# Cache copies spread over four tiles of a projection stage, and attention heads placed in pairs

### What does this kernel compute?

```python
def hybrid_layer(x, c, k_buf, v_buf, ...):
    h = rmsnorm(x, norm1_g) * (1 + scale1) + shift1
    aq, ak, av, mqk, mv, mo, mi, mf = jnp.split(h @ w_in, SPLITS, axis=-1)
    aq, ak = rmsnorm(aq, q_norm_g), rmsnorm(ak, k_norm_g)
    # prompt: attention of 8 heads, hd 64, dilated patterns, relative bias
    # sample: the same over concat([k_buf, ak]), and the window is shifted:
    k_new = last_rows(k_all, buf_len)        # 2048 rows; 2040 are old cache rows
    v_new = last_rows(v_all, buf_len)
    qk, conv_new = short_conv(mqk, conv_buf, conv_w, conv_b)
    hA, C_new, n_new, m_new = mlstm(mq, mk, mv, ig, lf, C0, n0, m0)
    mix = jnp.concatenate([hA, att], axis=-1) @ w_out
    x = x + gate1 * mix
    h2 = rmsnorm(x, norm2_g) * (1 + scale2) + shift2
    # peer: 8 heads x 16 picks of 128^2 experts, two rows of 1024 floats each, per token
    return x + gate2 * peer(h2, peer_wq, peer_keys, peer_u, peer_v)
```

### Which lines change?

The sixteen copies are no longer issued by ScalarE's queue at the start of the second stage. SyncE's queue issues them, four behind the rows of each of tiles 1 to 4. The wait for the convolution tail of the sample tile moves from ahead of that tile into it, ahead of its first use. In the last stage the heads of a prompt tile start at picks 5, 8, 13, 16, 21, 24, 29, 32 in every tile; before it was every third pick from 5 (last 26) for the first six tiles and every fourth (last 33) for the other two. What follows the heads moves along.

```diff
@@ stage1, sync
         def tile(i, rows, first):
             sp.wait_ge(sig["h"], i)
             sp.dma_start(x[0:rows], first).then_inc(sig["x_in"], 16)
+            if 1 <= i <= 4:
+                for b in (2 * i - 2, 2 * i - 1):
+                    for name in ("k_s", "v_s"):
+                        sp.dma_start(outs[name][b, 0:WBUF - DS], ins["cache_" + name[0]][b, DS:WBUF]).then_inc(sig["cache_out"], 16)
@@ stage1, scalar
-        act.wait_ge(sig["w_in_in"], 16 * KD)
-        for b in range(DB):
-            for name in ("k_s", "v_s"):
-                act.dma_start(outs[name][b, 0:WBUF - DS], ins["cache_" + name[0]][b, DS:WBUF]).then_inc(sig["cache_out"], 16)
@@ stage1, vector, tile
             else:
+                dve.wait_ge(sig["s_conv_in"], 16 * 8)
                 for c in range(8):
@@ stage1, vector
             tile(i, P, "p")
-        dve.wait_ge(sig["s_conv_in"], 16 * 8)
         tile(NT, NS, "s")
@@ slots
-        step = 3 if n < 6 else 4
-        at["head"] = [at["load"] + 3 + step * hh for hh in range(H_B)]
+        at["head"] = [at["load"] + 3 + 8 * (hh // 2) + 3 * (hh % 2) for hh in range(H_B)]
         at["rms"] = at["head"][-1] + 9
```

### What does the profiler show before the change?

The page is one execution under the profiler, slowest core; times in us unless marked ns, Lnnn a source line. Parts: engine busy times, 40 slices in busy tenths (PEclk is TensorE's granted clock), DMA queues, the critical chain, the costliest instruction groups (busy, mean ns, idle before and its releaser), DMA issues.

```text
span 4187.3 us, 38259 instructions
## 1 busy us (share of the span) xinstructions
PE 3507.9 (84%) x12228; PEld 1772.0 (42%) x12228; DVE 2391.9 (57%) x5587; ACT 1616.4 (39%) x4381; POOL 1283.8 (31%) x1204
## 2 busy tenths in 40 slices
PE   7299999678689879978987897898889789889877
PEld 1065665445335334433533453453445344425321
DVE  1044554326548746944874595478548656947744
ACT  0033233123443453454345444443543453333333
POOL 0000000011334433423442343344344334435433
PEclk9699999679799999998998999899999999999999
DMA  9796011875799999999998999899999999999998
GB/s 377 266 339 217 26 44 36 169 251 200 307 377 413 416 358 402 413 364 349 414 416 325 398 413 397 321 401 416 397 386 400 412 386 396 400 368 410 413 408 366
DMA packets 241245, 1420.21 MB, mean 339 GB/s; under 512 B 42963, under 2 KB 65875, under 8 KB 93315
## 3 DMA queue, kind: packets, MB, share of 16 engines
q0 software_dynamic: 168768, 1200.70, 71.4%
q1 hardware_dynamic: 68692, 132.05, 9.9%
q10 hardware_dynamic: 3584, 85.01, 5.7%
HBM read 1385.48 MB, written 98.73 MB: 354 GB/s over the span
## 4 chain that ended last, share of the span: by engine, by line
PE 32%; DMA 25%; DVE 11%; ACT 8%; issue 2%; POOL 1%; SPq 0%; ACTq 0%; POOLq 0%; DVEq 0%
PE psum L1335 21%; DMA mem<-in_experts,mem 20%; DVE mem L1631 6%; PE psum L1252 4%; PE psum L1234 3%; DMA mem<-key_cols 3%; ACT L1441 2%; DVE mem L1497 1%; ACT mem L1445 1%; DVE mem L1496 1%; ACT mem L1442 1%; DMA mem<-qkv_rows 1%; ACT L1362 1%; PE psum L1190 1%; ACT mem L1441 1%
## 5 line engine op out<-in xcount | busy, mean ns | idle before, releaser
L1335 PE MATMUL psum<-mem 128*128 128x512 f32 (+1 forms) x4352 | 2136.4, 624 | 376.9 <-ACT mem L1445 374.8
L1160 POOL DMA_INDIRECT mem<-in_experts,mem x1088 | 1218.0, 1120 | 1882.0 <-PE psum L1335 1814.7
L1631 DVE CUSTOM_DVE_ANT_0 mem<-mem 128x1024 f32<-128x1024 f32 x1088 | 1321.4, 1221 | 705.8 <-DMA mem<-in_experts,mem 694.5
L1335 PEld LDWEIGHTS psum<-mem 128*128 128x128 f32 (+1 forms) x4352 | 774.5, 193 | 1458.0 <-ACT mem L1445 733.4
L1441 ACT ACTIVATE mem<-mem 128x1 f32<-128x1 f32 x1088 | 219.3, 202 | 1579.1 <-DVE mem L1631 1574.6
L1445 ACT ACTIVATE mem<-mem 128x128 f32<-128x128 f32 (+1 forms) x1088 | 434.3, 399 | 35.7
L589 PE MATMUL psum<-mem 128*128 128x512 f32 (+3 forms) x864 | 342.7, 548 | 11.0 <-ACT mem L554 9.8
L1442 ACT ACTIVATE mem<-mem 128x1 f32<-128x1 f32 x1088 | 320.4, 294 | 35.3
L1252 PEld LDWEIGHTS psum<-mem 128*128 128x128 f32 x2304 | 274.4, 191 | 45.1 <-issue 41.7
L1252 PE MATMUL psum<-mem 128*128 128x128 f32 (+1 forms) x2304 | 282.1, 275 | 2.5 <-ACT mem L1391 2.5
L589 PEld LDWEIGHTS psum<-mem 128*128 128x128 f32 (+1 forms) x864 | 148.8, 190 | 178.4 <-issue 164.6
(11 more groups left out here) (259 smaller groups left out, 2577.6 us busy)
## 6 DMA issues: line engine op xcount, KB each, us to landing
out_k_s<-in_cache_k ACTq DMA_DIRECT2D x8, 4080.0 KB, 104.5
out_v_s<-in_cache_v ACTq DMA_DIRECT2D x8, 4080.0 KB, 117.2
mem<-in_w_ada SPq DMA_DIRECT2D x12, 2048.0 KB
mem<-mod_rows SPq DMA_DIRECT2D x34, 512.0 KB
mem<-in_experts,mem POOLq DMA_INDIRECT x1088
mem<-in_keys_t POOLq DMA_DIRECT2D x16, 1024.0 KB, 6.5
mem<-in_vals POOLq DMA_DIRECT2D x16, 1024.0 KB, 7.7
mem<-in_w_in ACTq DMA_DIRECT2D x8, 1796.0 KB, 40.5
```

Source lines behind the costliest of these rows:

```text
L1160: pool.indirect_dma_start(out=ring[:, g % N_SLOTS].rearrange("p a n -> p (a n)"), out_offset=None, in_=ins["experts"][:, :], in_offset=bas ...
L1335: mm = nc.tensor.matmul(psum[0:r, half], diag[:, g % 4, 0:r], ring[:, g % N_SLOTS, 1, half * 512:(half + 1) * 512], start=c == 0, stop=c = ...
L1631: v.tensor_tensor_reduce(row, row, h2[i % 2], 1.0, 0.0, ALU.mult, ALU.add, dots[:, c:c + 1]).then_inc(sig["dots"], 1)
```

### How fast was the old version?

| what | value |
|---|---|
| time, median of 3 | 4178.97 us (4177.4 to 4180.96) |
| the profiled execution | 4189.1 us, span 4187.3 us |
| TensorE / VectorE / ScalarE busy, share of span | 84% / 57% / 39% |
| moved by DMA | 1420.21 MB |
| mean time of one gather of 128 rows on GpSimd (issue work) | 1120 ns, 1088 of them |
| cache copies, each 4080 KB | median 104.5 us (keys) and 117.2 us (values) from issue to landing |

### Did it help?

Run time went down by 1.5%.

The changed kernel takes 4114.66 us (median of 4 runs, 4112.21 to 4130.82) against 4179.05 us before: a ratio of 0.9852, 95% interval 0.9824 to 0.988, so 64 us less. Its profiled execution has a span of 4112.9 us.

The account below looks back on a forecast made before the run. TensorE was taken to pace the projection stage once rows are there, and the gather of expert rows (DMA) the last stage. 4179 - 46 (start) - 8 (tail wait) - 18 (pairs) = 4107 us, range 4083 to 4135.

Parts of the forecast that it names:

- an earlier start: Projection stage: with nothing ahead of the load of the first rows, it takes 6 to 8 us, so the stage starts about 46 us earlier.
- the wait for the convolution tail: End of projection stage: VectorE's 21.3 us wait is not shortened, but gates and log terms go ahead of it, saving some 8 us.
- the pairs: Last stage: five picks between pairs cover the key reload, bringing DMA from about 380 to 394 GB/s; 18 us in all.
- TensorE stays fed: Projection stage: four copies, 16.3 MB, take 47 us of a 58 us tile, so each batch drains before the queued rows are needed.
- the strongest counter-argument: Rows of tiles 2 to 5 arrive about 15 us late each, denser search picks stall the gather; near 4190 us; slower 0.02.
- 2.5 windows: Last stage: some 2.5 windows of 387 us go from about 380 to 394 GB/s, gaining up to 13 us each.
- other causes: Last stage: part of the DMA shortfall has causes other than the key reload, so only 18 us were counted in all.
- Nothing gained for the last two tiles: Last stage, last two prompt tiles: three picks inside a pair instead of four gain nothing.

### Why was the prediction right in the sum and wrong in two of its terms?

The forecast was 4107 us, range 4083 to 4135; 4114.66 was measured. It was 4179 less 46 for an earlier start, 8 for the wait for the convolution tail and 18 for the pairs, that is, for heads three picks apart inside a pair and five between pairs. A pick is one gather of 128 expert rows, and a window of the last stage has 128 of them. Two terms were badly sized, in opposite directions: 54 us were forecast for the start and the tail together, and 25.9 measured; 18 for the pairs, and 42.6 measured. That the sum fits so closely is luck.

**The main cause.** The pairs carry most of the gain: with the new picks alone the kernel took 4137.08 us, 42.6 less than the kernel before, and with the copies and the tail wait alone 4153.72, 25.9 less. The pairs help because the one buffer of old keys is reloaded while something else runs. With the old picks, but the reloads sent to a spare place in DRAM where nobody waits for them, the kernel took 4113.81 us, 65.8 less. Where the attention work stands and how dense it is was therefore not what cost the time.

**The start: right in time, wrong in one reading.** The first rows were forecast 46 us earlier, once nothing stood ahead of them; they came 43.1 us earlier, at 157.1 instead of 200.2 us. But in the kernel before the rows were not issued behind all sixteen copies. They were issued at 146.88 us on SyncE's queue, between the second and the third copy on ScalarE's:

```profile
146.03 0.66 ACTq L497 DMA_DIRECT2D out_k_s<-in_cache_k  x1
...
156.29 9.84 ACTq L497 DMA_DIRECT2D out_v_s<-in_cache_v  x1
```

So the 53 us were the price of running beside the copies and not behind them. The same thing then happened to the stores.

**"TensorE stays fed": the step that failed.** Each batch of four copies was to drain within a tile of 58 us, before the rows queued behind it were needed. The batches did not come so evenly: the second was issued 14 us behind the first. Four copies are 16.7 MB and not 16.3, 48 us at 345 GB/s. Even so no engine waited for rows behind copies, which had been the strongest counter-argument. The forecast looked only at SyncE's queue. GpSimd's queue has the stores of each tile and, behind those of tile 0, 4 MB of zeros; all this shares the DMA engines with 67 MB of copies. In the changed kernel the second of the two stores of zeros took 146.1 us to land, the stores of tile 1 stood behind it, and VectorE waited 39.6 us before it could overwrite their buffer for tile 2. In the kernel before tile 2 did not wait for stores at all: it was written at 400.95 us, 29 us after the second store of zeros had landed at 371.8. In the changed kernel VectorE was ready for tile 2 at 350.3 us, and that store landed at 386.6. The early start was thus mostly spent waiting for a drain that had hardly moved. With the zeros issued behind tile 4 the wait was gone and the kernel took 4082.06 us, 32.6 less than the changed one. So the term for the start was worth about 10 us at the end of the stage, not 46.

**The tail wait: right in size, not tested alone.** 8 us were forecast. From the last rows to the first gather the three traces with the wait in its old place took 398.6 to 403.7 us, the five with the new place 389.1 to 397.9, about 9 us less on average. The copies moved in the same five kernels, so the share of the tail wait is argued and not shown.

**The pairs: right mechanism, size too small by more than half.** 18 us were forecast, and the pairs alone gave 42.6. Three assumptions were too careful. Only 2.5 windows were counted, those with DMA at 0.95 of its time, at up to 13 us each; between the traces of before and of the changed kernel windows 2 to 4 lost 19.5, 11.7 and 16.0 us, and windows 0 and 1, with DMA at 0.98, also lost 8.3 and 8.7. The ceiling was taken as 394 GB/s, from windows with heads four picks apart; the first three windows with pairs reach 403, 404 and 404, the next two 397 and 398. And part of the product was struck off for "other causes" that no row showed. The 79.9 us for which TensorE waited for keys were nearer to the gain: over the traces with the old picks and reloads and those with pairs the first five windows differ by 52 us on average.

**Nothing gained for the last two tiles: right, and probably some lost.** Their two windows took 737.0 to 742.0 us in the four traces with heads four picks apart there and 744.4 to 751.9 in the three with pairs, about 9 us more. The 52 us less these 9 are 43, which is what the pairs alone gave in time. With the heads four apart again in those tiles the changed kernel took 4109.23 us instead of 4114.66. Its ratio to the kernel before, 0.9837, has an interval of 0.9779 to 0.9896, which covers the 0.9852 of the changed kernel, so in the time this loss is not shown.

**What stays open.** With five picks inside a pair and three between, the waits for keys were only 9.3 us, yet the kernel took 4141.7 us, 27 more than the changed one. The values then have three picks as well and were waited for 17.1 us, against 4.1. But the kernel with its key reloads in a spare place waited 21.9 us for values and was fast. That order of picks also puts everything behind the heads two picks later. Which of these cost the 27 us was not found.

### What carries over to other kernels?

When a large transfer is moved so that something can start earlier, list every queue that shares the DMA engines with it, and ask which buffer is next to be overwritten: an earlier start reaches the old backlog sooner. A wait of one in-order engine is passed on through all engines that go through the same schedule; here its own row, 79.9 us, was a nearer guide to the gain than the mean DMA share, which gave 18. That is no rule, as waits of 21.9 us for values cost nothing that could be seen. Count the time for a single-buffered reload from its issue in the queue, behind whatever that queue waits for first, not from the moment at which the buffer is free.

### What was not expected of the hardware?

In the wait for the stores TensorE did nothing from 360 to 370 us, and the granted clock there was 0.50, the lower of its two levels, 1.2 GHz. It was still 0.50 from 390 to 400 us with TensorE busy for 7.52 of 10 us; without the wait the stretch from 320 to 380 us ran at 1.00, 2.4 GHz. That the stall cost more than its own length through this clock is not shown: the wait was 39.6 us in this trace and 35.9 to 36.1 in three others with the same projection stage, and without it the first gather came 33.8 us earlier than the mean of the four.

Two stores of zeros of 2048 KB each landed after 9.1 and 16.6 us once the copies were done and after 105.9 and 146.1 us beside the copies, while the loads of rows, 512 KB each and queued behind copies, landed within 43.4 us.
